# A weighted sum over gathered experts: the weight diagonals move from VectorE to ScalarE, in groups of four

## The chip, the cores and the metric

The kernel runs on one core of one Trainium2 chip. The metric is the device time of one execution in microseconds. The kernel before took 4086.78 us (median of 3 runs, 4083.04 to 4090.46). Engines are named as in the profile: PE (matrix engine), DVE (vector), ACT (activations), POOL (which issues the gathers), SP (which issues the other loads and stores).

## The reference

One layer of a decoder trunk for 1024 prompt rows and 8 sample rows of width 1024. A mixer (state space heads and gated linear attention) comes first; it is not touched. Then each row picks experts and adds a weighted sum of them. This last part is what the change concerns:

```python
top_s, pos = lax.top_k(cand, PEER_TOPK)            # 8 heads x 16 experts = 128 per row
idx = jnp.take_along_axis(cand_idx, pos, axis=-1)
g = jax.nn.softmax(top_s, axis=-1)
u = expert_down[idx]
act = jax.nn.gelu(jnp.einsum('thkd,td->thk', u, xb).astype(f32), approximate=False)
return jnp.einsum('thk,thkd->td', (g * act).astype(xb.dtype), expert_up[idx])
```

For every row there are 128 experts out of 16384; each has a down row and an up row of 1024 float32 numbers. The down row is multiplied with the input row (a dot product), a Gelu and the gate are applied, and the up row is added with this weight.

## The kernel before

The kernel has five phases in a row; the last, `experts` (L1698 on), is the one at issue. It takes the prompt rows in NT = 8 tiles of P = 128 rows, one row per partition. For a tile there are SLOTS = 128 slots, one for each chosen expert of a row. Slot k of tile n goes through five steps:

1. POOL gathers, by an indirect DMA, 128 pairs of down and up row (8 KB each, 1 MB in all) into buffer k % 8 of the ring `buf` (RING = 8; L1765). It waits for the semaphore `summed`, so for the matmuls of the slot eight before.
2. DVE waits for the landing and makes the dot products, `dot` (L1862), into column k of `dots`.
3. ACT applies the Gelu to that column, into `acts` (L1838).
4. DVE makes a 128x128 diagonal matrix, `spread_weight` (L1870): the identity times the column of `acts` times the column of `gate`. In program order the diagonal of slot k-1 comes behind the dot of slot k; the last of a tile follows its own dot.
5. PE multiplies diagonal and up rows, in two halves of 512 columns, and adds into two banks of PSUM over the whole tile (L1798). The profile shows four matmuls per slot. The last one raises `summed`.

Slots are taken in groups of four (GROUP = 4, so NG = 32 groups in a tile). Behind a group each engine runs pieces of the router for the next tile (class `Router`: projections on PE, top-16 search and numbering on DVE, copies and an Exp on ACT). The tables `PE_PIECES`, `ACT_PIECES` and `DVE_PIECES` say how many pieces follow each group: on PE one behind each of the groups 1 to 13, on DVE two to four behind most of the groups 8 to 25, four of them behind group 17. Behind the first group of a tile stands the finishing of the tile before (`Finish`): DVE reads the PSUM sum (`add`, L1662), PE waits for that reading before it starts the new sum, ACT makes the row norms.

ACT keeps a copy of the gates (`gate`) for each half of the tile. `Chain` (L79 on) is a helper: `step` lets an instruction raise a semaphore and then makes the same engine wait for it.

When all tiles are done, PE transposes the expert numbers of the 8 sample rows, and POOL gathers for them with one slot per row.

Of the kernel before, what the change touches and what calls it, by code (L numbers as in the profile page):

```python
# [25 lines left out]
P = 128  # L26
# [19 lines left out]
RING = 8  # L46
# [1651 lines left out]
def experts(g):  # L1698
# [5 lines left out]
    with ExitStack() as st:  # L1704
# [4 lines left out]
        idx, gate, h2 = sb("idx", [P, SLOTS], U32), sb("gate", [P, SLOTS]), sb("h2", [P, D])  # L1709
        dots, acts = sb("dots", [P, SLOTS]), sb("acts", [P, SLOTS])  # L1710
        diag = sb("diag", [P, RING, P])
        h2_kept, idx_kept, generated = sem("h2_kept"), sem("idx_kept"), sem("generated")
        landed = [sem(f"landed{s}") for s in range(RING)]
        dotted, gate_kept, acted = sem("dotted"), sem("gate_kept"), sem("acted")
        weighed, summed = sem("weighed"), sem("summed")

# [105 lines left out]
        def _(act):  # L1822
            A = nc.scalar.activation
            own = rt.scalar(act, 0)
            drive(own, 10)
            def tile(n, first):
                route = rt.scalar(act, n + 1)
                for q in range(NG):
                    if q in (0, NG // 2):
                        half = 0 if q == 0 else 1  # L1830
                        gs = slice(half * HALF_SLOTS, (half + 1) * HALF_SLOTS)
                        act.wait_ge(rt.gated, n * 2 + half + 1)
                        if not first:
                            act.wait_ge(weighed, n * SLOTS)
                        A(gate[:, gs], rt.gate[:, gs], ACT.Copy).then_inc(gate_kept, 1)
                    for k in range(q * GROUP, (q + 1) * GROUP):
                        act.wait_ge(dotted, n * SLOTS + k + 1)
                        A(acts[:, k:k + 1], dots[:, k:k + 1], ACT.Gelu).then_inc(acted, 1)  # L1838
                    if first:
                        drive(own, FIRST_ACT_PIECES.get(q, 0))  # L1840
                    drive(route, ACT_PIECES.get(q, 0))
                    if q == 0 and not first:
                        fin.scalar(act, n - 1, P)
# [7 lines left out]
            for b in range(NS):  # L1851
                act.wait_ge(s_dotted, b + 1)
                A(acts[:, b:b + 1], dots[:, b:b + 1], ACT.Gelu).then_inc(s_acted, 1)
            fin.scalar(act, NT, NS)

        @block.vector
        def _(dve):
            V = nc.vector

            def dot(s, row, out, sem):  # L1860
                down = buf[s][:, 0:D]
                V.scalar_tensor_tensor(out=down, in0=down, scalar=1.0, in1=row, op0=ALU.mult, op1=ALU.mult,  # L1862
                                       accum_out=out).then_inc(sem, 1)

            def spread_weight(n, k):
                if k in (0, HALF_SLOTS):
                    dve.wait_ge(gate_kept, n * 2 + 1 + k // HALF_SLOTS)
                dve.wait_ge(summed, n * SLOTS + k + 1)
                dve.wait_ge(acted, n * SLOTS + k + 1)
                V.tensor_scalar(diag[:, k % RING, :], g.ident[:], acts[:, k:k + 1], gate[:, k:k + 1],  # L1870
                                ALU.mult, ALU.mult).then_inc(weighed, 1)

# [3 lines left out]
            def tile(n, first):  # L1876
# [5 lines left out]
                for k in range(SLOTS):  # L1882
                    dve.wait_ge(landed[k % RING], n * PER + 16 * (k // RING) + 16)
                    dot(k % RING, h2[:], dots[:, k:k + 1], dotted)
                    if k:
                        spread_weight(n, k - 1)
                    if k % GROUP == GROUP - 1:
                        if k == SLOTS - 1:
                            spread_weight(n, k)
                        if first:  # L1890
                            drive(own, FIRST_DVE_PIECES.get(k // GROUP, 0))
                        drive(route, DVE_PIECES.get(k // GROUP, 0))
# [18 lines left out]
            def weigh(b):  # L1911
                dve.wait_ge(s_acted, b + 1)

                V.scalar_tensor_tensor(out=wpad[:, b, :], in0=g.eye8[:, b, :], scalar=acts[:, b:b + 1],
                                       in1=bcast(turned[:, 1, b:b + 1], [P, NS]), op0=ALU.mult,
# [86 lines left out]
```

## Time and profile before

| | |
|---|---|
| median of 3 runs | 4086.78 us |
| the profiled execution | 4083.04 us, span 4081.6 us |
| expert stage | from about 1386 us to the end |
| PE busy | 3369.3 us, 83% of the span |
| DVE busy | 2606.9 us, 64% |
| ACT busy | 666.1 us, 16% |
| POOL busy | 1318.6 us, 32% |
| mean granted PE clock | 0.931 of full speed |

The span is the time from the first to the last instruction of the profiled execution; the remaining 1.4 us lie around it. Busy shares are means over the whole program, and the stages differ, so what bounds the expert stage is read from stretches inside it. In the timelines a row begins with its start and its duration in us; "x4" means that four instructions are merged into a row; the brackets tell how long the engine sat idle before and what ended that. A dot that was "released by DMA" started when its gather had landed.

### The profile page before, as it was taken

The page shows a single profiled execution, that of the slowest core. Times are in us where ns is not written, and L with a number is a line of the kernel's source. Part 1 is how long each engine was busy: PE and PEld are TensorE (multiplying, and loading weights), DVE is VectorE, ACT ScalarE, POOL GpSimd, SP SyncE. Part 2 cuts the span into 40 slices and gives each one's busy share as a digit, 9 for nine tenths or more (in the row PEclk, how much of TensorE's full clock was granted, in tenths as well). Part 3 has the DMA queues.
Part 4 walks back from the last instruction along what each step waited for, and adds up shares of the span by engine and source line. Part 5 has one row for each costly group of instructions (what it writes and reads, how often), then busy time and mean ns, then how long its engine had stood idle before and what let it go on. Part 6 is the DMA issues. An engine that isn't in the chain of part 4 may idle for free.

```text
span 4081.6 us, 40859 instructions
## 1 busy us (share of the span) xinstructions
PE 3369.3 (83%) x11665; PEld 1847.2 (45%) x11665; DVE 2606.9 (64%) x5760; ACT 666.1 (16%) x1751; POOL 1318.6 (32%) x1251
## 2 busy tenths in 40 slices
PE   5898997469997698798788789779779888878876
PEld 1897774125554453253344335335325334434432
DVE  4541101736664588768868857967876876885785
ACT  3110112123443111111111111111111111111111
POOL 0110110500000144444444444434444444444442
PEclk8999997679999799999999999899999999999998
DMA  7332210742331699999999999999999999999997
GB/s 307 91 110 95 83 62 26 263 170 78 93 93 67 279 401 414 422 414 410 416 410 426 403 405 422 404 406 427 405 409 422 408 420 410 410 421 405 426 399 298
DMA packets 210779, 1268.45 MB, mean 311 GB/s; under 512 B 26081, under 2 KB 51305, under 8 KB 74138
## 3 DMA queue, kind: packets, MB, share of 16 engines
q0 software_dynamic: 159760, 1114.83, 65.9%
q1 hardware_dynamic: 50834, 151.67, 10.4%
q8 instruction: 54, 0.88, 0.1%
q14 instruction: 131, 1.07, 0.1%
HBM read 1218.12 MB, written 48.29 MB: 310 GB/s over the span
## 4 chain that ended last, share of the span: by engine, by line
DMA 25%; PE 21%; DVE 10%; issue 9%; POOL 1%; DVEq 0%; POOLq 0%; ACT 0%; SPq 0%
DMA e_buf<-in_experts,e_idx 25%; PE ps L1798 16%; PE ps L1528 4%; DVE e_diag L1870 1%; POOL e_buf L1765 1%; DVE r_row L1617 1%; DVE r_work L1616 1%; DVE r_top L1572 1%; DVE r_iu L1576 1%; DVE r_pos L1576 1%; DVE e_buf L1862 1%; DVE r_work L1613 1%; DVE r_work L1581 1%; DVE r_v L1572 1%; DMA e_buf<-in_experts,e_idxT 0%
## 5 line engine op out<-in xcount | busy, mean ns | idle before, releaser
L1798 PE MATMUL ps<-e_buf,e_diag 128*128 128x512 f32 x4096 | 1963.2, 627 | 456.8 <-DVE e_diag L1870 386.6
L1765 POOL DMA_INDIRECT e_buf<-in_experts,e_idx x1024 | 1164.0, 1137 | 1410.8 <-PE ps L1798 1245.2
L1862 DVE SCALAR_TENSOR_TENSOR e_buf<-e_buf,e_h 128x1024 f32<-128x1024 f32 x1024 | 1252.5, 1224 | 565.6 <-DMA e_buf<-in_experts,e_idx 549.4
L1798 PEld LDWEIGHTS ps<-e_buf,e_diag 128*128 128x128 f32 x4096 | 774.9, 198 | 1566.5 <-issue 849.7
L1838 ACT ACTIVATE e_acts<-e_dots 128x1 f32<-128x1 f32 x1024 | 206.1, 203 | 2285.9 <-DVE e_buf L1862 2285.6
L1870 DVE TENSOR_SCALAR e_diag<-ident,e_acts,e_gate 128x128 f32<-128x128 f32 x1024 | 352.9, 345 | 24.2 <-ACT e_acts L1838 23.5
L1528 PEld LDWEIGHTS ps<-r_h2T,r_wq 128*128 128x128 f32 x2304 | 269.2, 193 | 34.1 <-issue 34.1
L1528 PE MATMUL ps<-r_h2T,r_wq 128*128 128x128 f32 x2304 | 269.8, 276 | 3.1 <-DMA r_wq<-in_w_query 3.1
L856 PE MATMUL ps<-xo_w_out,xo_catT 128*128 128x512 f32 x512 | 224.6, 592 | 1.7 <-DVE xo_x L889 1.7
L74 PE MATMUL ps<-p_wth,hT_high 128*128 128x512 f32 (+1 forms) x432 | 170.6, 395 | 10.9 <-PEq L439 10.9
L76 PE MATMUL ps<-p_wth,hT_low 128*128 128x512 f32 (+1 forms) x432 | 171.1, 396 | 0.0
L75 PE MATMUL ps<-p_wtl,hT_high 128*128 128x512 f32 (+1 forms) x432 | 170.4, 395 | 0.0
L74 PE MATMUL ps<-hT_high,p_wh 128*128 128x344 f32 x480 | 154.8, 323 | 10.8 <-DVE p_wl L69 10.8
L76 PE MATMUL ps<-hT_high,p_wl 128*128 128x344 f32 x480 | 154.2, 321 | 0.0
L75 PE MATMUL ps<-hT_low,p_wh 128*128 128x344 f32 x480 | 154.2, 321 | 0.0
L856 PEld LDWEIGHTS ps<-xo_w_out,xo_catT 128*128 128x128 f32 x512 | 96.7, 190 | 117.6 <-issue 117.2
L64 DVE CAST p_wth<-p_wt 128x4096 fp32r<-128x4096 f32 x6 | 13.8, 2293 | 199.2 <-PE ps L76 190.8
L907 POOL DMA_DIRECT2D x_d<-xo_x x8 | 4.3, 541 | 408.3 <-DVE xo_x L889 408.3
L610 POOL DMA_DIRECT2D proj_d<-p_ev x54 | 31.6, 585 | 281.0 <-ACT p_ev L645 281.0
L74 PEld LDWEIGHTS ps<-hT_high,p_wh 128*128 128x128 f32 x480 | 91.0, 190 | 11.7 <-DVE p_wl L69 11.7
L74 PEld LDWEIGHTS ps<-p_wth,hT_high 128*128 128x128 f32 (+1 forms) x432 | 76.9, 178 | 34.7 <-issue 11.2
L76 PEld LDWEIGHTS ps<-hT_high,p_wl 128*128 128x128 f32 x480 | 91.1, 190 | 0.0
(352 smaller groups left out, 2825.8 us busy)
## 6 DMA issues: line engine op xcount, KB each, us to landing
m_w<-in_w_mod SPq DMA_DIRECT2D x12, 2048.0 KB, 9.2
e_buf<-in_experts,e_idx POOLq DMA_INDIRECT x1024, 11.3
p_wt<-in_w_rows SPq DMA_DIRECT2D x6, 2048.0 KB, 8.4
proj_d<-p_ev POOLq DMA_DIRECT2D x48, 256.0 KB, 2.3
x_zgv<-proj_d SPq DMA_DIRECT2D x8, 1536.0 KB
p_w<-in_w_chan SPq DMA_DIRECT2D x20, 512.0 KB, 4.2
r_wq<-in_w_query SPq DMA_DIRECT2D x4, 2048.0 KB, 14.2
xbc_d<-p_res POOLq DMA_DIRECT2D x12, 516.0 KB, 3.0
```

What stands on the lines that cost most here:

```text
L74: nc.tensor.matmul(out, lhsT[0], rhs[0], start=start, stop=False)
L75: nc.tensor.matmul(out, lhsT[0], rhs[1], start=False, stop=False)
L76: return nc.tensor.matmul(out, lhsT[1], rhs[0], start=False, stop=stop)
L856: last = g.nc.tensor.matmul(g.bank(cols, rows=rs), self.catT[:, k, 0:rs], self.w[:, k, cols * 512:(cols + 1) * 512], start=(k == 0), stop= ...
L1528: last = nc.tensor.matmul(g.bank(4 + b, cols=P, at=m * P), self.wq[:, b, k, m * P:(m + 1) * P], self.h2T[:, k, :], start=(k == 0), stop=(k ...
L1572: last = V.max(vals[:, u, first:first + 8], src(u))
L1576: last = V.max_index(idxs[:, u, first:first + 8], vals[:, u, first:first + 8], src(u))
L1765: return pool.indirect_dma_start(out=buf[s][:], out_offset=None, in_=io["experts"], in_offset=bass.IndirectOffsetOnAxis(ap=numbers, axis=0 ...
L1798: last = nc.tensor.matmul(g.bank(cols), diag[:, k % RING, :], buf[k % RING][:, D + cols * 512:D + (cols + 1) * 512], start=(k == 0), stop= ...
L1838: A(acts[:, k:k + 1], dots[:, k:k + 1], ACT.Gelu).then_inc(acted, 1)
L1862: V.scalar_tensor_tensor(out=down, in0=down, scalar=1.0, in1=row, op0=ALU.mult, op1=ALU.mult, accum_out=out).then_inc(sem, 1)
L1870: V.tensor_scalar(diag[:, k % RING, :], g.ident[:], acts[:, k:k + 1], gate[:, k:k + 1], ALU.mult, ALU.mult).then_inc(weighed, 1)
```

## The change

The diagonals are made by ACT and no longer by DVE, and the weights are computed four at a time. For a group of four slots ACT waits for all four dots, applies one Gelu to the four columns, waits for itself, makes four columns of a new tile `wts` (a Copy of `acts` scaled by `gate`), waits for itself, and then makes the four diagonals, each a Copy of the identity scaled by a column of `wts`. Each diagonal raises `weighed`, as before, after a wait for the release of its ring place. The copies of the gates go through the same chain. In the sample part only the name of a tile changes.

```diff
             def tile(n, first):
+                ch = Chain(act, wch, n * (2 + 2 * NG))
                 route = rt.scalar(act, n + 1)
                 for q in range(NG):
                     if q in (0, NG // 2):
                         half = 0 if q == 0 else 1
                         gs = slice(half * HALF_SLOTS, (half + 1) * HALF_SLOTS)
                         act.wait_ge(rt.gated, n * 2 + half + 1)
-                        if not first:
-                            act.wait_ge(weighed, n * SLOTS)
-                        A(gate[:, gs], rt.gate[:, gs], ACT.Copy).then_inc(gate_kept, 1)
+                        ch.step(A(gate[:, gs], rt.gate[:, gs], ACT.Copy))
+                    ks = slice(q * GROUP, (q + 1) * GROUP)
+                    act.wait_ge(dotted, n * SLOTS + (q + 1) * GROUP)
+                    ch.step(A(acts[:, ks], dots[:, ks], ACT.Gelu))
                     for k in range(q * GROUP, (q + 1) * GROUP):
-                        act.wait_ge(dotted, n * SLOTS + k + 1)
-                        A(acts[:, k:k + 1], dots[:, k:k + 1], ACT.Gelu).then_inc(acted, 1)
+                        last = A(wts[:, k:k + 1], acts[:, k:k + 1], ACT.Copy, scale=gate[:, k:k + 1])
+                    ch.step(last)
+                    for k in range(q * GROUP, (q + 1) * GROUP):
+                        act.wait_ge(summed, n * SLOTS + k + 1)
+                        A(diag[:, k % RING, :], g.ident[:], ACT.Copy, scale=wts[:, k:k + 1]).then_inc(weighed, 1)
...
-            def spread_weight(n, k):
-                if k in (0, HALF_SLOTS):
-                    dve.wait_ge(gate_kept, n * 2 + 1 + k // HALF_SLOTS)
-                dve.wait_ge(summed, n * SLOTS + k + 1)
-                dve.wait_ge(acted, n * SLOTS + k + 1)
-                V.tensor_scalar(diag[:, k % RING, :], g.ident[:], acts[:, k:k + 1], gate[:, k:k + 1],
-                                ALU.mult, ALU.mult).then_inc(weighed, 1)
...
                     dot(k % RING, h2[:], dots[:, k:k + 1], dotted)
-                    if k:
-                        spread_weight(n, k - 1)
                     if k % GROUP == GROUP - 1:
-                        if k == SLOTS - 1:
-                            spread_weight(n, k)
```

On DVE, in the loop over the tiles, behind the long router piece of group 17 (L1616 to L1631 are router work, L1862 is the dot, L1870 the diagonal). Before:

```order
L1616 TENSOR_TENSOR r_work<-r_work,r_inum 128x1024
L89 REGISTER_ALU
L1617 TENSOR_REDUCE r_row<-r_work 128x64
L1624 SCALAR_TENSOR_TENSOR r_num<-r_row 128x64
L1628 CAST r_idx<-r_num 128x64
L1631 TENSOR_TENSOR r_e<-r_top 128x64
L1883 REGISTER_ALU
L1862 SCALAR_TENSOR_TENSOR e_buf,e_dots<-e_buf,e_h 128x1024
L1868 REGISTER_ALU
L1870 TENSOR_SCALAR e_diag<-ident,e_acts,e_gate 128x128
```

And now, at the same place (the dot is L1866 in the changed file):

```order
L1616 TENSOR_TENSOR r_work<-r_work,r_inum 128x1024
L89 REGISTER_ALU
L1617 TENSOR_REDUCE r_row<-r_work 128x64
L1624 SCALAR_TENSOR_TENSOR r_num<-r_row 128x64
L1628 CAST r_idx<-r_num 128x64
L1631 TENSOR_TENSOR r_e<-r_top 128x64
L1879 REGISTER_ALU
L1866 SCALAR_TENSOR_TENSOR e_buf,e_dots<-e_buf,e_h 128x1024 x8
```

The diagonal behind the first dot, which is that of the last slot of the group before, has gone from this place; eight dots stand in a row.

On ACT, in the same loop, for one group of slots. Before, four Gelus of one column each (L1838):

```order
L1837 REGISTER_ALU
L1838 ACTIVATE e_acts<-e_dots 128x1
L1837 REGISTER_ALU
L1838 ACTIVATE e_acts<-e_dots 128x1
L1837 REGISTER_ALU
L1838 ACTIVATE e_acts<-e_dots 128x1
L1837 REGISTER_ALU
L1838 ACTIVATE e_acts<-e_dots 128x1
```

And now (`e_wts` are the weights, L1842 makes the diagonals):

```order
L1835 REGISTER_ALU
L1836 ACTIVATE e_acts<-e_dots 128x4 [waits m_high]
L89 REGISTER_ALU
L1838 ACTIVATE e_wts<-e_acts,e_gate 128x1 [waits m_low]
L1838 ACTIVATE e_wts<-e_acts,e_gate 128x1 x3
L89 REGISTER_ALU
L1841 REGISTER_ALU [waits m_low]
L1842 ACTIVATE e_diag<-ident,e_wts 128x128 [waits p_gts]
L1841 REGISTER_ALU
L1842 ACTIVATE e_diag<-ident,e_wts 128x128 [waits p_gts]
```

The names behind "waits" are those of semaphores whose numbers this phase uses again: m_high is the one for the dots, m_low ACT's wait for itself, p_gts the one for the release of a ring place. One Gelu, four weights and four diagonals stand where four Gelus stood, with two waits for ACT itself between them. The order on PE and POOL is as before.

## Rows read from the trace of the kernel before

**Rows 1.** The page, part 5: the costliest groups of the expert stage.

```profile
L1765 POOL DMA_INDIRECT e_buf<-in_experts,e_idx x1024 | 1164.0, 1137 | 1410.8 <-PE ps L1798 1245.2
L1862 DVE SCALAR_TENSOR_TENSOR e_buf<-e_buf,e_h 128x1024 f32<-128x1024 f32 x1024 | 1252.5, 1224 | 565.6 <-DMA e_buf<-in_experts,e_idx 549.4
L1838 ACT ACTIVATE e_acts<-e_dots 128x1 f32<-128x1 f32 x1024 | 206.1, 203 | 2285.9 <-DVE e_buf L1862 2285.6
L1870 DVE TENSOR_SCALAR e_diag<-ident,e_acts,e_gate 128x128 f32<-128x128 f32 x1024 | 352.9, 345 | 24.2 <-ACT e_acts L1838 23.5
```

**Rows 2.** Stretches: busy time of PE, PEld, DVE, ACT, POOL; clock, DMA share, GB/s.

```profile
1600.00:3900.00 2300.00, 1918.24 (x5629) 909.99 (x5628) 1720.56 (x4248) 290.84 (x1054) 1015.73 (x904) 0.95 0.99 414
2240.00:2260.00 20.00, 15.56 (x32) 6.64 (x32) 17.51 (x55) 4.51 (x12) 9.91 (x8) 0.86 0.83 323
2340.00:2360.00 20.00, 16.25 (x35) 5.56 (x34) 12.04 (x25) 1.62 (x8) 7.97 (x9) 1.00 1.01 428
2390.00:2410.00 20.00, 19.93 (x46) 9.24 (x47) 12.57 (x23) 6.81 (x14) 9.61 (x8) 0.85 0.85 321
```

**Rows 3.** Timelines of a quiet stretch: start, duration, instruction, idle time before it.

```profile
2350.10 1.23 DVE L1862 SCALAR_TENSOR_TENSOR e_buf<-e_buf,e_h 128x1024 f32<-128x1024 f32 x1 [0.96 <-DMA e_buf<-in_experts,e_idx]
...
2352.55 1.23 DVE L1862 SCALAR_TENSOR_TENSOR e_buf<-e_buf,e_h 128x1024 f32<-128x1024 f32 x1 [0.96 <-DMA e_buf<-in_experts,e_idx]
...
2353.70 0.35 DVE L1870 TENSOR_SCALAR e_diag<-ident,e_acts,e_gate 128x128 f32<-128x128 f32 x1
...
2354.11 1.98 PE L1798 MATMUL ps<-e_buf,e_diag 128*128 128x512 f32 x4 [0.47 <-DVE e_diag L1870]
...
2356.87 0.94 POOL L1765 DMA_INDIRECT e_buf<-in_experts,e_idx  x1 [1.51 <-PE ps L1798]
...
2369.73 1.22 DVE L1862 SCALAR_TENSOR_TENSOR e_buf<-e_buf,e_h 128x1024 f32<-128x1024 f32 x1 [0.96 <-DMA e_buf<-in_experts,e_idx]
```

**Rows 4.** PE's timeline: runs of matmuls behind gaps of different length.

```profile
2260.10 2.41 PE L1798 MATMUL ps<-e_buf,e_diag 128*128 128x512 f32 x5 [1.99 <-DVE e_diag L1870]
...
2390.07 16.88 PE L1798 MATMUL ps<-e_buf,e_diag 128*128 128x512 f32 x32 [10.20 <-DVE f_y L1662]
...
2528.92 3.68 PE L1798 MATMUL ps<-e_buf,e_diag 128*128 128x512 f32 x4 [2.36 <-DVE e_diag L1870]
```

**Rows 5.** Timelines of DVE and POOL at the dip in mid-tile.

```profile
2232.83 1.23 DVE L1862 SCALAR_TENSOR_TENSOR e_buf<-e_buf,e_h 128x1024 f32<-128x1024 f32 x1 [0.90 <-DMA e_buf<-in_experts,e_idx]
...
2234.24 1.22 DVE L1616 TENSOR_TENSOR r_work<-r_work,r_inum 128x1024 f32<-128x1024 f32 x1
...
2242.16 0.34 DVE L1870 TENSOR_SCALAR e_diag<-ident,e_acts,e_gate 128x128 f32<-128x128 f32 x1
...
2246.87 1.79 POOL L1765 DMA_INDIRECT e_buf<-in_experts,e_idx  x1 [8.09 <-PE ps L1798]
...
2247.77 0.34 DVE L1870 TENSOR_SCALAR e_diag<-ident,e_acts,e_gate 128x128 f32<-128x128 f32 x1
...
2248.97 1.10 POOL L1765 DMA_INDIRECT e_buf<-in_experts,e_idx  x1 [0.30 <-issue]
...
2252.98 1.23 DVE L1862 SCALAR_TENSOR_TENSOR e_buf<-e_buf,e_h 128x1024 f32<-128x1024 f32 x1 [1.35 <-DMA e_buf<-in_experts,e_idx]
```

**Rows 6.** ACT's groups and timeline by shape; a gather's time from issue to landing.

```profile
L1554 ACT ACTIVATE r_qT<-ps 128x512 f32<-128x512 f32 x36 | 21.0, 583 | 32.6 <-PE ps L1528 32.6
...
L1564 ACT ACTIVATE r_e<-r_e 128x64 f32<-128x64 f32 x18 | 4.6, 256 | 15.6 <-DVE r_e L1631 15.4
...
2249.57 0.29 ACT L1838 ACTIVATE e_acts<-e_dots 128x1 f32<-128x1 f32 x2
...
DMA to landing us min/median/max: 5.3/11.3/21.4
```

**Rows 7.** The timeline at the end of the prompt tiles.

```profile
4032.07 1.23 DVE L1862 SCALAR_TENSOR_TENSOR e_buf<-e_buf,e_h 128x1024 f32<-128x1024 f32 x1 [1.29 <-DMA e_buf<-in_experts,e_idx]
...
4037.25 0.22 PE L1810 MATMUL ps<-ident,r_num 8*128 8x8 f32 x1
```

More of the change, by code:

```diff
@@ L1709, in experts @@
         idx, gate, h2 = sb("idx", [P, SLOTS], U32), sb("gate", [P, SLOTS]), sb("h2", [P, D])
-        dots, acts = sb("dots", [P, SLOTS]), sb("acts", [P, SLOTS])
+        dots, acts, wts = sb("dots", [P, SLOTS]), sb("acts", [P, SLOTS]), sb("wts", [P, SLOTS])
         diag = sb("diag", [P, RING, P])
@@ L1713, in experts @@
         landed = [sem(f"landed{s}") for s in range(RING)]
-        dotted, gate_kept, acted = sem("dotted"), sem("gate_kept"), sem("acted")
-        weighed, summed = sem("weighed"), sem("summed")
+        dotted, wch, weighed, summed = sem("dotted"), sem("wch"), sem("weighed"), sem("summed")
         idxT, turned = sb("idxT", [P, NS], U32), sb("turned", [P, 2, NS])
@@ L1852, in _ @@
                 act.wait_ge(s_dotted, b + 1)
-                A(acts[:, b:b + 1], dots[:, b:b + 1], ACT.Gelu).then_inc(s_acted, 1)
+                A(wts[:, b:b + 1], dots[:, b:b + 1], ACT.Gelu).then_inc(s_acted, 1)
             fin.scalar(act, NT, NS)
@@ L1912, in weigh @@
                 dve.wait_ge(s_acted, b + 1)
-                V.scalar_tensor_tensor(out=wpad[:, b, :], in0=g.eye8[:, b, :], scalar=acts[:, b:b + 1],
+                V.scalar_tensor_tensor(out=wpad[:, b, :], in0=g.eye8[:, b, :], scalar=wts[:, b:b + 1],
                                        in1=bcast(turned[:, 1, b:b + 1], [P, NS]), op0=ALU.mult,
```

## The prediction, made before the changed kernel was run

> **What bounds the kernel now.** I read the page first, then busy time by stretches, then the timelines of a quiet stretch and of two disturbed ones. The change touches only the last stage, the experts: 1024 slots (8 tiles of 128), each with one gather of 1 MB, one dot product on DVE, one Gelu on ACT, one diagonal on DVE, four matmuls on PE. It runs from 1386 us to the end. The page shows DVE with 1252.5 + 352.9 us in dots and diagonals, ACT with 206.1 us of Gelus, and DVE waiting 549.4 us for gathers [rows 1]. Neither of the two is the limit. The stretches tell what is: from 1600 to 3900 us the DMA engines are 0.99 busy and move 414 GB/s; in an undisturbed stretch they move 428, and DVE is busy for only 12.0 of 20 us and ACT for 1.6 [rows 2]. A dot starts every 2.45 us there, each ended by its gather's landing [rows 3]. So a tile cannot take less than 128 x 2.45 = 314 us, whoever makes the diagonals; it takes about 329.
>
> Most of the rest is other transfers and two dips per tile: from 2240 to 2260 us the engines move 323 GB/s, from 2390 to 2410 us 321 [rows 2]. Against 428 that is 20 x (1 - 323/428) = 4.9 us and 5.0 us of transfer time lost. The second is the tile boundary (PE waits 10.20 us for the reading of the previous sum [rows 4]). The first comes from DVE: after dot 71 of the tile (counted from 0; 2232.83) it runs 6.9 us of router work from 2234.24 on, and only after this and dot 72 does it make the diagonal of slot 71, at 2242.16. So the gather into that buffer is issued at 2246.87, and its dot can start 6.1 us later [rows 5].
>
> **Can the ring of eight buffers still keep the DMA engines fed?** This is the question the change puts. A buffer's turn takes 8 x 2.45 = 19.6 us. Now a gather is issued 12.86 us before its dot (2356.87 to 2369.73), and the buffer was held 6.77 before that (from 2350.10): to the end of the next slot's dot (2.45 + 1.15), to the start of its matmuls behind the diagonal (0.41), the matmuls (1.98), and 0.78 until POOL issues [rows 3].
>
> After the change the first slot of a group of four waits for the other three dots: 3 x 2.45 = 7.35. Then, from the last dot's start: 1.27 until the Gelu starts (a dot's 1.23 and a little), 0.20 for it, the four 128x1 copies (two such ACTs take 0.29 together, so 0.20 + 3 x 0.1 = 0.5), two waits on itself of about 0.05, and the first 128x128 diagonal. No row shows that shape on ACT; 128x64 takes 0.26 and 128x512 0.58 [rows 6], so 0.26 to 0.58, and I take 0.31, near the smaller shape. With 0.06 until PE starts that is 2.4. With 1.98 + 0.77 the hold is 7.35 + 2.4 + 2.75 = 12.5, and 7.0 to 7.1 us are left for the gather (6.0 if everything uncertain on ACT is at its upper end). What does a gather need when nothing queues ahead of it? The shortest in the trace is 5.3, and 6.1 is what it took at the dip behind a longer issue of 1.79 instead of 0.94 [rows 5, 6]. So it fits, with 0.9 to 1.7 to spare. The second to fourth slots follow at 1.72 a slot, since five matmuls take 2.41 and four 1.98, so one more 0.43 [rows 3, 4]; that is less than 2.45, and they have more room. ACT's own load is small: per group 0.2 + 0.5 + 4 x about 0.26 = 1.9 of 9.8 us.
>
> **Terms, for the whole stage.**
> - Freed DVE time, 352.9 us: worth nothing by itself, since DVE waits for landings anyway. Router pieces on DVE do delay the dots: 4.7 for four dots plus the piece has to fit in 9.8, the 6.9 us piece does not fit, and the next longest, about 5, just does.
> - PE's clock. PE now works 4 x 1.72 + 0.26 = 7.1 us and then stands for 2.7. After a gap of 2.36 four matmuls took 3.68 instead of 1.98, after a gap of 1.99 five took 2.41, which is the high rate [rows 4]. A group that starts at the low rate (1.2 GHz) holds its first slot 1.7 longer, which is 0 to 0.8 beyond the room. Thirteen of a tile's 32 groups have router matmuls behind them that fill the gap; of the other 19 I let six start slow, at 0.2: 8 x 6 x 0.2 = +10. Bounds: 0, and 8 x 19 x 0.8 = +120.
> - The middle dip. Slot 71 is no longer held by the router piece, its gather goes out about 3 us earlier and lands on time. But slot 72 is released only after dots 72 to 75: last dot at about 2244.3, PE at 2246.7, issue at 2249.5 (2251.2 at the slow clock), against 2248.97 for the same buffer now [rows 5]. I take -0.5 a tile, -4; bounds -4.9 and +2 a tile, -39 to +16.
> - The tile boundary. PE waits there for four dots and the reading of the sum, both before and after; DVE does three diagonals less before it, 3 x 0.34, but the fourth dot's landing takes most of that back. ACT's finishing work for the previous tile stands between its groups 0 and 1, and meanwhile PE has group 0 to do (32 matmuls took 16.88 there [rows 4], so 16 about 8.4). Taken as 0; bounds -0.5 and +1.5 a tile.
> - The end. Now the last dot starts at 4032.07, and PE is done and transposes at 4037.25 [rows 7]; the sample rows' gathers wait for that, a chain with nothing beside it. After: last dot + 2.4 + 7.1 = 4041.6, or 4043.3 at the slow clock. +4.4 to +6.1; I take +5.
> - The start of the stage: the ninth gather waits for four dots instead of one, still ahead of the queue of eight: +1 (0 to +3).
> - ACT's table loads stay as many. The waits added on ACT have only ACT's router pieces behind them; each of these is needed by PE or DVE a group or more later.
>
> Sum: +10 - 4 + 0 + 5 + 1 = +12. The profiled execution took 4083.04 with a span of 4081.6, so it goes to about 4095; the median of the runs shown is 3.7 above it, and I forecast 4098.
>
> A rule that speaks for the other side: a gather's issue takes POOL 1137 ns on the mean, but 0.94 in the quiet stretch, where it lies over no diagonal; the one of 1.79 at 2246.87 lies over the diagonal at 2247.77 [rows 1, 3, 5]. The Trainium skill, "SBUF — State Buffer", section "SBUF: two separate sides", says that a DVE operation in a two-port mode locks GpSimd out of its port, so that it cannot write descriptors for its DMAs. By that rule, the trace agrees, removing the diagonals from DVE speeds every issue. I have used it nowhere in the sum; with a saturated queue an earlier issue brings nothing, at the dips it would bring up to 0.85 per gather.
>
> **Rivals.**
> - Faster. The middle dip mostly closes, because slot 71 is released in time and issues take 0.94: half of 39 us saved, -20, with the end's +5 and the start's +1: -14, time 4073. For it: the dip's cause [rows 5]. Against it: grouping moves the delay from slot 71 to slot 72.
> - No difference to be told. Room of 1.7 is enough even for slow starts: -4 + 5 + 1 = +2, up to +8: time 4089.
> - Much slower: the ring runs dry in most turns. One mechanism: ACT's chain or PE's slow start makes the first slot of a group late. It decides from the point where the hold passes 19.6 - 5.3 to 6.1 = 13.5 to 14.3. If ACT's shapes are at the upper end (0.27 more for the diagonal, 0.3 more for the copies, 0.2 for its waits and register work) and half of the groups start slow, 16 of 32 groups a tile lose 0.6 to 0.9 each: 8 x 16 x 0.6 = +77, up to +115, and +6 at the end and the start. Time about 4170 to 4208. For it: PE's 2.7 us gaps. Against it: both must come together.
> - The change does not do what it says: diagonals would wait on ACT for something else (the release of the ring's slot). That release is eight slots back, long past; 3 in 100, counted with the much slower one.
>
> **How the numbers follow.** A measurement of this kernel tells 0.2%, 8 us. The forecast case (+4 to +25, so 4091 to 4112) 0.47, the much slower one 0.16, no difference 0.22, faster 0.15. The forecast case reaches a little below +8, so slower 0.57, same 0.28, faster 0.15. The range goes from the faster case, 4073, to 4145, leaving out the far end of the slow rival.
>
> **What would show it.** Right: DMA busy at 0.98 to 0.99 over 1600 to 3900; gathers landing 7 to 9 us after issue instead of 11 to 13; PE runs of 16 matmuls with gaps near 2.7; mean gather issue near 0.95 us; the transposes starting 9.6 to 11.3 us after the last dot's start instead of 5.2. Granted clock below 0.95 and more runs of PE behind a gap would show the clock term. Wrong: DVE's wait for gathers growing by more than the time it has gained (352.9) points to the slow rival; 420 GB/s over the stretch to the faster one.

## The result: slower by 6.5%, far outside the range

The changed kernel takes 4351.11 us (median of 5 runs, 4346.67 to 4356.64), the kernel before 4086.46 on the same occasion (5 runs, 4083.04 to 4090.46): the ratio is 1.065, with a 95% interval of 1.0636 to 1.0664. The forecast was 4098 with a range up to 4145. The direction was right, by terms that are small beside what came. The size was not: +265 us where +12 stood, and even the "much slower" rival, which names the mechanism, ended at 4208.

The page of the kernel after, part 5; columns as in [rows 1]:

```profile
L1797 PE MATMUL ps<-e_buf,e_diag 128*128 128x512 f32 x4096 | 2045.7, 658 | 628.3 <-ACT e_diag L1842 627.7
L1866 DVE SCALAR_TENSOR_TENSOR e_buf<-e_buf,e_h 128x1024 f32<-128x1024 f32 x1024 | 1247.7, 1226 | 1098.7 <-DMA e_buf<-in_experts,e_idx 1084.2
L1764 POOL DMA_INDIRECT e_buf<-in_experts,e_idx x1024 | 1200.1, 1172 | 1612.2 <-PE ps L1797 1411.0
L1836 ACT ACTIVATE e_acts<-e_dots 128x4 f32<-128x4 f32 x256 | 52.6, 205 | 2087.6 <-DVE e_buf L1866 2087.5
L1842 ACT ACTIVATE e_diag<-ident,e_wts 128x128 f32<-128x128 f32 x1024 | 327.2, 390 | 25.8
L1838 ACT ACTIVATE e_wts<-e_acts,e_gate 128x1 f32<-128x1 f32 x1024 | 218.6, 284 | 10.1 <-ACT e_acts L1836 2.2
```

Set it against [rows 1]. DVE has lost its 352.9 us of diagonals, a dot costs the same (1226 against 1224 ns), and DVE's wait for gathers has grown from 549.4 to 1084.2: by 535, more than the time it gained. This is the sign that the prediction named for the slow rival. Landed gathers don't pile up behind a busy engine: over slots 256 to 1015 a landed one waits 0.42 us on the mean for its dot, where it was 0.83 before, and ACT sits idle for 2087.6 us before its Gelus.

Busy time by stretches after (PE, PEld, DVE, ACT, POOL; clock, DMA share, GB/s), which answers to the first row of [rows 2]:

```profile
1600.00:3900.00 2300.00, 1819.00 (x5033) 877.96 (x5032) 1385.97 (x3119) 578.84 (x1977) 956.61 (x826) 0.89 0.95 376
```

The transfers run at 376 GB/s instead of 414. The stage moves the same gathers, so it must take 414/376 = 1.10 times as long: of some 2650 us that is 268, all of the loss. So the question is only why the gathers are issued too late to keep the DMA engines full.

The timeline of a group after, where [rows 3] are before:

```profile
2337.89 1.22 DVE L1866 SCALAR_TENSOR_TENSOR e_buf<-e_buf,e_h 128x1024 f32<-128x1024 f32 x1 [1.77 <-DMA e_buf<-in_experts,e_idx]
...
2345.78 1.23 DVE L1866 SCALAR_TENSOR_TENSOR e_buf<-e_buf,e_h 128x1024 f32<-128x1024 f32 x1 [1.71 <-DMA e_buf<-in_experts,e_idx]
...
2347.05 0.20 ACT L1836 ACTIVATE e_acts<-e_dots 128x4 f32<-128x4 f32 x1 [5.55 <-DVE e_buf L1866]
...
2347.28 0.85 ACT L1838 ACTIVATE e_wts<-e_acts,e_gate 128x1 f32<-128x1 f32 x4
...
2348.25 1.28 ACT L1842 ACTIVATE e_diag<-ident,e_wts 128x128 f32<-128x128 f32 x4
...
2348.70 8.83 PE L1797 MATMUL ps<-e_buf,e_diag 128*128 128x512 f32 x16 [3.77 <-ACT e_diag L1842]
...
2352.59 1.23 DVE L1866 SCALAR_TENSOR_TENSOR e_buf<-e_buf,e_h 128x1024 f32<-128x1024 f32 x1 [0.27 <-DMA e_buf<-in_experts,e_idx]
...
2353.16 1.48 POOL L1764 DMA_INDIRECT e_buf<-in_experts,e_idx  x1 [6.50 <-PE ps L1797]
```

The first slot's dot starts at 2337.89, the fourth's at 2345.78, its matmuls at 2348.70, and POOL can issue the next gather into that buffer only at 2353.16. The buffer is held for 15.3 us here; before, it was 6.77. PE begins this group at the low clock (8.83 us for 16 matmuls, where the next group at 2360.36 took 7.13), and POOL has sat idle for 6.50 us with nothing it may issue.

I averaged this over the stage (slots 256 to 1015), worked out from the issues and landings in each trace, for the first slot of each four. "Held" runs from the landing to the issue of the next gather into that buffer, "under way" from issue to landing; together they are one turn of the ring. The last three rows are experiments told below. (In the trace of the kernel after one landing record of buffer 0 is missing; its landings are taken as the last record before the dot.)

```
                         held us   under way us   turn us   (turn - 20.7) x 128   measured
before                    10.0        10.7          20.7
after                     14.7         7.9          22.6        +243                +265
grouped in fours, DVE     13.8         8.1          21.9        +154                +165
slot by slot, ACT          8.4        12.0          20.4         -38                 -43
groups of two, ACT        10.2        10.3          20.5         -26                 -35
```

The stage has 1024/8 = 128 turns, and the turn times that gives the loss of every kernel here within 25 us. A stage is made of its turns, so this only says that the loss is spread over all of it; what the table adds is how a turn is split. In the kernel after, the hold of the first slot has grown by 4.7 us; 2.8 of it came out of the time under way, and 1.9 went into the turn. The table also sets right a number of [rows 3]: 6.77 was the hold in a quiet stretch, from the dot on; the mean over the stage, from the landing on and with router pieces and tile boundaries, is 10.0.

### The profile page after: what moved, and what is told of

Read it like the earlier page. It is cut to its first block, busy times and chain, and to the rows that moved or that the text cites. A ratio compares the mean times of both kernels' runs of the same rounds, so it can differ in the third digit from the quotient of the medians.

```text
span 4345.3 us, 39670 instructions
## 1 busy us (share of the span) xinstructions
PE 3465.6 (80%) x11665; PEld 1919.4 (44%) x11665; DVE 2356.5 (54%) x4736; ACT 1058.9 (24%) x3031; POOL 1357.3 (31%) x1251
## 4 chain that ended last, share of the span: by engine, by line
PE 27%; DMA 25%; issue 8%; ACT 3%; POOL 3%; DVE 3%; POOLq 0%; ACTq 0%; DVEq 0%; SPq 0%
DMA e_buf<-in_experts,e_idx 25%; PE ps L1797 23%; PE ps L1528 4%; POOL e_buf L1764 3%; ACT e_wts L1838 2%; DVE e_buf L1866 2%; ACT e_diag L1842 1%; ACT e_acts L1836 1%; DMA e_buf<-in_experts,e_idxT 0%; DVE r_row L1617 0%; DVE r_work L1616 0%; DMA r_wq<-in_w_query 0%; POOLq L58 0%; DVE r_work L1613 0%; PE ps L1815 0%
## 5 line engine op out<-in xcount | busy, mean ns | idle before, releaser
L1797 PE MATMUL ps<-e_buf,e_diag 128*128 128x512 f32 x4096 | 2045.7, 658 | 628.3 <-ACT e_diag L1842 627.7
L1866 DVE SCALAR_TENSOR_TENSOR e_buf<-e_buf,e_h 128x1024 f32<-128x1024 f32 x1024 | 1247.7, 1226 | 1098.7 <-DMA e_buf<-in_experts,e_idx 1084.2
L1764 POOL DMA_INDIRECT e_buf<-in_experts,e_idx x1024 | 1200.1, 1172 | 1612.2 <-PE ps L1797 1411.0
L1797 PEld LDWEIGHTS ps<-e_buf,e_diag 128*128 128x128 f32 x4096 | 843.1, 211 | 1759.6 <-issue 999.9
L1836 ACT ACTIVATE e_acts<-e_dots 128x4 f32<-128x4 f32 x256 | 52.6, 205 | 2087.6 <-DVE e_buf L1866 2087.5
L1842 ACT ACTIVATE e_diag<-ident,e_wts 128x128 f32<-128x128 f32 x1024 | 327.2, 390 | 25.8
L1838 ACT ACTIVATE e_wts<-e_acts,e_gate 128x1 f32<-128x1 f32 x1024 | 218.6, 284 | 10.1 <-ACT e_acts L1836 2.2
L64 DVE CAST p_wth<-p_wt 128x4096 fp32r<-128x4096 f32 x6 | 13.8, 2292 | 199.1 <-PE ps L76 190.7
L645 ACT ACTIVATE p_ev<-ps 128x512 f32<-128x512 f32 (+1 forms) x54 | 32.3, 598 | 280.2 <-PE ps L76 280.2
```

Of the source, the lines that this page charges most:

```text
L645: nc.scalar.activation(evs[n % 6][0:rs, :], g.bank(n % 6, rows=rs), func).then_inc(tevac, 1)
L1764: return pool.indirect_dma_start(out=buf[s][:], out_offset=None, in_=io["experts"], in_offset=bass.IndirectOffsetOnAxis(ap=numbers, axis=0 ...
L1797: last = nc.tensor.matmul(g.bank(cols), diag[:, k % RING, :], buf[k % RING][:, D + cols * 512:D + (cols + 1) * 512], start=(k == 0), stop= ...
L1836: ch.step(A(acts[:, ks], dots[:, ks], ACT.Gelu))
L1838: last = A(wts[:, k:k + 1], acts[:, k:k + 1], ACT.Copy, scale=gate[:, k:k + 1])
L1842: A(diag[:, k % RING, :], g.ident[:], ACT.Copy, scale=wts[:, k:k + 1]).then_inc(weighed, 1)
```

## The experiments

The theory: the hold for four dots, not ACT, starves the ring, since a buffer released that late leaves too little lead for its gather. It is A in the recorded expectations, which name their rivals beside it: ACT as a slower place for the diagonals (B), ACT's longer chain (C), and PE's clock (D), which fell from 0.95 to 0.89; E and F come with the later runs. Ratios are against the kernel before, run beside each on the same chip.

### Grouping alone, and ACT alone

The first takes the kernel before, diagonals on DVE, and only groups them in fours. The second takes the changed kernel, diagonals on ACT, and only removes the grouping.

```diff
--- the kernel before, grouped
-                    for k in range(q * GROUP, (q + 1) * GROUP):
-                        act.wait_ge(dotted, n * SLOTS + k + 1)
-                        A(acts[:, k:k + 1], dots[:, k:k + 1], ACT.Gelu).then_inc(acted, 1)
+                    ks = slice(q * GROUP, (q + 1) * GROUP)
+                    act.wait_ge(dotted, n * SLOTS + (q + 1) * GROUP)
+                    A(acts[:, ks], dots[:, ks], ACT.Gelu).then_inc(acted, 1)
...
-                    if k:
-                        spread_weight(n, k - 1)
                     if k % GROUP == GROUP - 1:
-                        if k == SLOTS - 1:
-                            spread_weight(n, k)
+                        for j in range(k - GROUP + 1, k + 1):
+                            spread_weight(n, j)
--- the kernel after, slot by slot
...
+                        act.wait_ge(dotted, n * SLOTS + k + 1)
+                        ch.step(A(acts[:, k:k + 1], dots[:, k:k + 1], ACT.Gelu))
+                        ch.step(A(wts[:, k:k + 1], acts[:, k:k + 1], ACT.Copy, scale=gate[:, k:k + 1]))
                         act.wait_ge(summed, n * SLOTS + k + 1)
```

> The kernel before with grouping alone: one Gelu on ACT for the four dots of a group, and then four diagonals on DVE; nothing moves to ACT. Theory A (the ring: a buffer of a group's first slot is held until the fourth dot, and a gather needs about 8.2 us between issue and landing while the ring is short of work): hold = 7.35 for three more dots + 1.27 + 0.2 + 0.1 + 0.4 for the diagonal + 2.75 for matmuls and release = 12.1, plus about 0.7 for slow starts of PE; a turn of eight slots is then 21.0 us against 22.3 in the changed kernel, 128 turns, so 4351 - 166 = about 4185. Theory B (the move to ACT costs the time): about the time before, 4087. Theory C (only ACT's long chain matters): close to 4087 too.

> The changed kernel without grouping: ACT makes Gelu, weight and diagonal for each slot as soon as its dot is there. Theory A: the hold is 1.27 + 0.2 + 0.07 + 0.28 + 0.07 + 0.45 + 2.75 = 5.1 us, 1.7 less than in the kernel before, so the DMA engines are kept full and the dip in mid-tile shrinks: 4055 to 4085. Theory B (the move to ACT costs the time): 4200 or more, ACT being busy 1.2 us per slot.

Grouping alone, on DVE: 4249.88 (4235.78 to 4255.8), ratio 1.0411 (1.0394 to 1.0429). ACT alone: 4042.25 (4039.22 to 4045.76), ratio 0.9901 (0.9884 to 0.9917), faster than both kernels. So ACT as the place of the diagonals is not what costs: 165 us of the 265 come with the grouping and no ACT diagonal at all, more than the 100 that the theory gave it, and the single version came out below its expectation. The stretch of the grouped DVE version, and below it that of the single one on ACT:

```profile
1600.00:3900.00 2300.00, 1856.19 (x5263) 903.09 (x5262) 1646.61 (x4022) 155.76 (x369) 1005.88 (x858) 0.92 0.98 390
```

```profile
1600.00:3900.00 2300.00, 1943.71 (x5685) 927.25 (x5684) 1522.05 (x3449) 924.00 (x2880) 1118.47 (x918) 0.95 1.00 419
```

The other 101 us come with the move of a grouped chain to ACT. In the grouped DVE version the same step of the timeline reads:

```profile
2347.28 1.22 DVE L1862 SCALAR_TENSOR_TENSOR e_buf<-e_buf,e_h 128x1024 f32<-128x1024 f32 x1
...
2348.55 0.20 ACT L1838 ACTIVATE e_acts<-e_dots 128x4 f32<-128x4 f32 x1 [10.56 <-DVE e_buf L1862]
2348.79 1.11 DVE L1870 TENSOR_SCALAR e_diag<-ident,e_acts,e_gate 128x128 f32<-128x128 f32 x4 [0.27 <-ACT e_acts L1838]
...
2349.19 7.13 PE L1798 MATMUL ps<-e_buf,e_diag 128*128 128x512 f32 x16 [1.89 <-DVE e_diag L1870]
```

From the last dot's start to PE it takes 2349.19 - 2347.28 = 1.91 us; in the kernel after, 2348.70 - 2345.78 = 2.92. One microsecond more in every turn is 128 us if all of it counts. On the mean over the stage this step takes 2.36 and 3.19 us, and the hold 13.8 and 14.7 (table above).

Why the single version wins is seen in its timeline:

```profile
2350.58 1.23 DVE L1863 SCALAR_TENSOR_TENSOR e_buf<-e_buf,e_h 128x1024 f32<-128x1024 f32 x1 [1.20 <-DMA e_buf<-in_experts,e_idx]
2350.75 1.87 POOL L1764 DMA_INDIRECT e_buf<-in_experts,e_idx  x1 [1.71 <-PE ps L1797]
...
2353.02 1.23 DVE L1863 SCALAR_TENSOR_TENSOR e_buf<-e_buf,e_h 128x1024 f32<-128x1024 f32 x1 [1.21 <-DMA e_buf<-in_experts,e_idx]
...
2354.85 0.40 ACT L1839 ACTIVATE e_diag<-ident,e_wts 128x128 f32<-128x128 f32 x1
...
2358.06 0.94 POOL L1764 DMA_INDIRECT e_buf<-in_experts,e_idx  x1 [0.56 <-issue]
```

The buffer of the dot at 2353.02 is refilled from 2358.06, after 5.04 us. Before, it was 6.77, since DVE made a slot's diagonal only behind the next slot's dot [rows 3]. On the mean over the stage the hold of the first slots falls from 10.0 to 8.4. So the wait for the next dot, which is gone, was worth more than ACT's three instructions cost.

### PE's clock

Eighteen matmuls of 128x128 that nothing uses fill PE's gap behind each group that has no router matmuls.

```diff
+                        if k // GROUP not in PE_PIECES:
+                            for _ in range(18):
+                                nc.tensor.matmul(g.bank(2, cols=P), g.ident[:], g.ident[:], start=True, stop=True)
```

> The changed kernel with 18 small matmuls of no use (128x128, into a free bank) behind each group that has no router matmuls, so that PE's gaps shrink from about 3 to 1 us and the clock stays high. Theory A with the clock as a part of it: the first slot's hold falls by what slow starts cost, some 0.7 to 1.0 us on the mean, so 90 to 130 us less, about 4240. Theory D (slow clock is the main cause): near 4110. If the clock does not matter: 4351.

4335.03 (4333.8 to 4336.47), ratio 1.0616 (1.0599 to 1.0634), with the granted clock over the stretch up at 0.98:

```profile
1600.00:3900.00 2300.00, 2179.59 (x9611) 1352.29 (x9610) 1386.15 (x3121) 583.39 (x1995) 979.71 (x830) 0.98 0.97 378
```

The clock was lifted above that of the kernel before, and the transfers stayed at 378 GB/s; the expectations of a larger gain failed. But this run doesn't measure what the clock costs, because the added matmuls took the place of the gap and more. PE's timeline has them at L1805, 36 for the 18 of the program:

```profile
2345.68 7.03 PE L1797 MATMUL ps<-e_buf,e_diag 128*128 128x512 f32 x16
2352.55 4.18 PE L1805 MATMUL ps<-ident 128*128 128x128 f32 x36
2356.57 7.03 PE L1797 MATMUL ps<-e_buf,e_diag 128*128 128x512 f32 x16
```

PE has no gap left here, and a group comes every 2356.57 - 2345.68 = 10.89 us, which by itself is a turn of 21.8. Over the stage the first slot's matmuls became 0.49 us shorter (2.12 for 2.61), and PE started them 0.63 later after the last dot (3.82 for 3.19); the hold stayed (14.8 for 14.7), and so did the turn of 22.6. So 16 us is what was left of the gain, not the price of the clock.

The trace of the kernel after gives a bound. There 76 of 190 groups begin at the low clock, and the 16 matmuls of a group take 8.00 us on the mean where 7.13 is the high rate. If each of these 0.87 us went into the turn, that would be 128 x 0.87 = 111 of the 265 us; this is an estimate of the most that it can be, and D needed 241. The low clock comes with PE's gaps and so with the grouping, and acts by lengthening the hold. Its own share, between nothing and 111, was not isolated.

### What a gather needs

The disputed quantity by itself: gathers of the same shape with nothing else. All computation is left out, so the output isn't the reference's; one run, 64 gathers each with 1, 2, 3, 4, 5, 6 and 8 in flight, the next one issued when the oldest has landed.

```diff
+            for depth in (1, 2, 3, 4, 5, 6, 8):
+                start = n
+                for _ in range(N):
+                    m = n - depth
+                    if m >= start:
+                        wait_apart(pool, landed[m % RING], 16 * (m // RING + 1))
...
+                    pool.indirect_dma_start(out=buf[n % RING][:], out_offset=None, in_=io["experts"],
...
```

> Gathers alone: POOL issues the same 1 MB gathers (distinct rows, no other engine works), 64 each with 1, 2, 3, 4, 5, 6 and 8 in flight; all else is left out. Theory A: with 8 down to 4 in flight one gather lands every 2.45 us; with 3 about 2.6, with 2 about 3.3 to 4, with 1 about 6. So a gather needs 8 us and not 5.3 between issue and landing before the DMA engines are full. The rival (a strict queue, in which a gather lands 2.45 us behind the one before as soon as 5.3 us have passed since its issue): 2 in flight give 2.65, 3 give 2.45.

Stretches of the trace inside the seven parts, in that order (POOL's busy time, clock, DMA share, GB/s):

```profile
20.00:400.00 380.00, 53.38 (x57) 1.00 0.44 157
440.00:640.00 200.00, 54.47 (x59) 1.00 0.85 308
660.00:820.00 160.00, 51.31 (x55) 1.00 0.98 362
850.00:990.00 140.00, 52.32 (x56) 1.00 1.01 422
1012.00:1150.00 138.00, 51.51 (x55) 1.00 1.01 418
1180.00:1310.00 130.00, 49.11 (x53) 1.00 1.01 422
1345.00:1465.00 120.00, 45.63 (x49) 1.00 1.01 422
```

One gather of 1.049 MB at a time moves 157 GB/s, so one every 6.7 us (5.92 of that from issue to landing, as the mean of the part). Two in flight give 308, three 362, four 422, and more give no more. From issue to landing the median is 5.9 us with one and with two in flight, 8.0 with three, 9.2 with four. The shortest time of a single gather, on which I had built "it fits", is the time at 157 to 308 GB/s. Note the row with three: the DMA share is 0.98 there, hardly below that of four, while the rate is 14% lower. The share of busy time can't tell a full queue from a nearly full one; the GB/s can.

This can be held against the kernels. From each trace I counted for what share of the time (slots 256 to 1015) how many gathers were under way, weighted the rates above with these shares (422 for four and more), and set the result against what the gathers of that stretch moved:

```
                         at most three under way   estimate GB/s   moved GB/s
before                            14%                  412            406
after                             62%                  372            371
grouped in fours, DVE             56%                  381            385
slot by slot, ACT                  6%                  418            412
groups of two, ACT                15%                  412            411
in fours, longer chain            69%                  363            365
```

The number under way alone gives the rate of every kernel within 6 GB/s (moved: the gathers alone, without the other transfers that the views count). That is what ties the loss to the ring.

### Groups of two

The changed kernel with `k0` in steps of two: one Gelu, two weights and two diagonals.

```diff
-                    ks = slice(q * GROUP, (q + 1) * GROUP)
-                    act.wait_ge(dotted, n * SLOTS + (q + 1) * GROUP)
...
+                    for k0 in range(q * GROUP, (q + 1) * GROUP, 2):
+                        act.wait_ge(dotted, n * SLOTS + k0 + 2)
```

> The changed kernel with groups of two on ACT instead of four. Theory A (a buffer may be held 19.6 us less the 9.2 that a gather takes with four in flight, so about 10.4): the first slot of a pair is held 2.45 + 1.27 + 0.2 + 0.1 + 0.37 + 0.1 + 0.45 + 2.75 = 7.7 us, within the room, so 4042 to 4060, like the version without groups. Theory E (every grouping costs in proportion to the slots waited for, a third of the 309 us between groups of four and none): about 4145.

4050.64 (4041.89 to 4058.85), ratio 0.9907 (0.9884 to 0.993), with 418 GB/s. The hold is 10.2 against 8.4 slot by slot (table above), and the gathers are still under way for 10.3, above the 9.2 of four in flight. The cost of grouping is not in proportion to the group: it sets in between two and four (three was not run).

### A longer chain, in fours and in pairs

If the lead is what is short, a delay of ACT's chain must cost much with groups of four and little with groups of two. Three copies of the identity that nothing uses go between the Gelu and the weights:

```diff
+                    for j in range(3):
+                        A(spare[:, j, :], g.ident[:], ACT.Copy)
```

> The changed kernel (groups of four) with three 128x128 copies of no use between the Gelu and the weights of each group, so that every hold is about 0.9 us longer (four such copies in a row take 1.28). Theory A: the ring has no room left, so the delay is paid in every one of the 128 turns of the ring: + 115, 4465. Theory F (ACT's load in sum counts, not its place): + 256 x 0.9 = 230 at the most, or nothing if ACT's idle time takes it.

> The same delay of 0.9 us in the version with groups of two, where it comes 512 times instead of 256. Theory A: the hold of the first slot goes from 7.7 to 8.6 us, still within the room of 10.4, so the time changes by less than 10 us from 4051. Theory F (load): twice as many delays cost more than in the run before this.

ACT's timeline of one group, with the copies on the second row:

```profile
2345.28 0.20 ACT L1837 ACTIVATE e_acts<-e_dots 128x4 f32<-128x4 f32 x1 [5.96 <-DVE e_buf L1869]
...
2345.52 0.71 ACT L1839 ACTIVATE e_spare<-ident 128x128 f32<-128x128 f32 x3
...
2346.13 0.84 ACT L1841 ACTIVATE e_wts<-e_acts,e_gate 128x1 f32<-128x1 f32 x4
...
2347.08 1.28 ACT L1845 ACTIVATE e_diag<-ident,e_wts 128x128 f32<-128x128 f32 x4
```

The diagonals start 1.80 us after the Gelu instead of 1.20 (2348.25 - 2347.05), so the delay is 0.60, not the 0.9 expected. In fours: 4389.63 (4383.44 to 4395.09), ratio 1.0761 (1.0742 to 1.0779), so 39 us more than the kernel after by the medians, 45 by the ratios (these two ran on another chip). In pairs: 4060.85 (4053.99 to 4067.53), ratio 0.9956 (0.9939 to 0.9973), so 10 us more by the medians, 20 by the ratios, which is more than the 10 that the theory allowed. Pairs have twice as many delays and lose less: that is against F, by which they would cost more, and for the theory.

The size in fours is not what the theory says: 39/0.60 = 65 to 45/0.60 = 75 us per microsecond, little more than half of the 128 that stand if every turn pays. The trace shows where the rest went. The first slot's hold grew from 14.69 to 15.47 us, the time under way fell from 7.93 to 7.55, and the turn rose from 22.63 to 23.02 only. From the grouped DVE version to the kernel after, the hold grew from 13.75 to 14.69, the time under way fell from 8.08 to 7.93, and the turn rose from 21.86 to 22.63: 0.77 x 128 = 99, the 101 us. Why a longer hold is taken out of the time under way in one case and out of the turn in the other stays open.

### The middle dip, and how far the single version goes

The long router piece at mid-tile was moved one group earlier (`DVE_PIECES`: 3 and 3 behind the groups 16 and 17), in the kernel before and in the single version; then, in the latter, DVE also reads the old sum behind the first dot of a tile and not the fourth.

```diff
-DVE_PIECES = {8: 2, 9: 3, 11: 2, 12: 3, 13: 2, 14: 2, 15: 2, 16: 2, 17: 4, 19: 4, 20: 4, 21: 3, 22: 3, 23: 3,
+DVE_PIECES = {8: 2, 9: 3, 11: 2, 12: 3, 13: 2, 14: 2, 15: 2, 16: 3, 17: 3, 19: 4, 20: 4, 21: 3, 22: 3, 23: 3,
...
-                    if k == GROUP - 1 and not first:
+                    if k == 0 and not first:
```

> The kernel before with the router work on DVE spread otherwise: three pieces behind group 16 and three behind group 17 instead of two and four, so that the longest stretch is about 4.5 us instead of 6.9. If that stretch causes the dip in mid-tile, up to 4.9 us a tile come back: 4050 to 4070. If the dip has another cause: 4085.

> The version without groups on ACT, with the same spreading of the router pieces as in the run before this. If that version gained its 43 us in the same dip, little is left to gain: 4030 to 4042. If its gain lies elsewhere, the two add up: about 4015.

> As the run before this, and DVE reads the previous tile's sum behind the first dot of a tile instead of the fourth. PE's wait at the tile boundary ends up to three dots earlier; one or two us a tile, 8 to 16 us: 4015 to 4030. If DVE must wait there for PE's last matmuls anyway: no difference to the run before.

Before with moved pieces: 4076.23 (4072.13 to 4082.06), ratio 0.9979 (0.9968 to 0.9989): the dip [rows 5] is worth about 10 us to be had this way, not the 39 that I had as its full size, and less than the 4050 to 4070 expected. The dip itself is mostly gone: from 2240 to 2260 us the trace has 420 GB/s for 323, though 388 in the 20 us before. Single with moved pieces: 4040.26 (4038.47 to 4043.05), ratio 0.9888 (0.9872 to 0.9905). With the early reading as well: 4044.79 (4041.98 to 4048.81), ratio 0.9901 (0.9884 to 0.9917). The three single versions can't be told apart, so moving the pieces and the early reading add nothing to the gain of the single version. With transfers at 419 GB/s against the 422 of gathers alone, there is little left in the ring.

## Why the prediction was wrong, point by point

**What bounds the kernel: held.** In the kernel before, gathers near the full rate set the pace, and no engine is the limit. That the freed DVE time is worth nothing by itself was not tried alone; in the single version, which gains 1%, DVE waits 795.0 us for gathers, where it waited 549.4, so most of it did turn into waiting.

**What a gather needs when nothing queues ahead: the step that failed.** I took 5.3 to 6.1 us from the shortest landing and from one gather at the dip [rows 5, 6], and set it against the 7.0 left. But a ring that gives each gather only that long has two or three in flight (5.3 to 6.1 over 2.45), and the depth measurement shows what they carry: 308 and 362 GB/s, with four needed for 422 at 9.2 us. The gather's time alone is a latency; whether the ring keeps up is a matter of rate. Put right, the deciding point of the slow rival is a hold of about 19.6 - 9.2 = 10.4 us, not 13.5 to 14.3, and my own forecast hold of 12.5 was already past it. The runs agree as far as they go: holds of 10.2 and 10.6 (pairs, without and with the delay) kept 418 GB/s, one of 13.8 did not, and nothing between was run. The same rows would have allowed this: [rows 3] have a gather issued 12.86 us before its dot, so about five of 2.45 in flight at the rate of 428, and no row showed that rate with fewer.

The Trainium skill, "DMA: Bandwidth & Descriptors", section "Measured (HBM→SBUF, 128 partitions, SWDGE, issued from GpSimd)", lists 6.15 us and 341 GB/s for a transfer of 1 MB and 425 for 16 MB. By that rule a lone 1 MB transfer can't hold the full rate, which the depths show too: 157 with one in flight. The two figures of that row differ, as 1.049 MB in 6.15 us is 170 GB/s; the run has 1.049 MB in 5.92 us, which is 177, so it bears out the time and not the 341.

**The hold: under-sized by 2.2.** 12.5 was predicted from the dot on; the first slots of the stage have 14.7 from the landing on, 13.7 from the dot on. By parts, as means over these 190 slots: 1.03 from the landing to the dot, which the sum left out; 7.00 to the fourth dot (7.35 predicted); 3.19 from there to PE (2.4); 2.61 for the four matmuls (1.98), as 76 of the 190 start at the low clock; 0.86 to the issue (0.77). On ACT's part the four copies take 0.85 and not 0.5, the diagonal 0.39 and not 0.31. I read 0.1 per further copy off a merged row of two Gelus [rows 6]; it is 0.19. That is some 0.4 of the 0.8; the rest is PE's start behind the diagonal, 0.71 after the diagonal's start on the mean where 0.37 stood. The Trainium skill has the ACT sizes: "ScalarE: Activation LUTs", section "What ACT_TABLE_LOAD costs", gives 186 ns and 0.833 per element with 93 more for each operand read through a pointer, and an overlap of 93 between neighbours. An estimate by these figures is 280 ns for a copy at a pitch of 187 and 386 for a diagonal; the trace agrees, with medians of 281 and 387:

```profile
L1842 ACT ACTIVATE e_diag<-ident,e_wts x1024: 384/387/403, 1408.9 to 4292.3; 128x128 f32<-128x128 f32 x171
```

**The rivals.** "Much slower" is what happened, with a chance of 0.16. Its argument against itself, that slow ACT shapes and slow PE starts must come together, rested on the wrong deciding point. The grouped DVE version has no ACT shapes at all and lost 165 us; slow starts it had, in 65 of 190 groups, so that they weren't needed isn't shown. In the kernel after, both came. Its price was low by its own terms too: 12.5 + 0.77 + 1.7 = 15.0 passes the point of 13.5 by 1.5 us, not 0.9: 8 x 16 x 1.5 = 192 instead of 115. "Faster" (the dip closes) and "no difference" rested on the same spare room that did not exist.

**The terms.** PE's clock had +10 with bounds of 0 and 120, from six slow starts in a tile's 32 groups. The stage has 76 in 190, so 13 of 32, and with no room in the ring each of them counts: the estimate above allows up to 111. The term's size is not isolated, but its count was half of what came, and the room that it was measured against was not there. The end had +4.4 to +6.1. In the kernel after, the timeline there reads:

```profile
4288.93 1.22 DVE L1866 SCALAR_TENSOR_TENSOR e_buf<-e_buf,e_h 128x1024 f32<-128x1024 f32 x1 [1.21 <-DMA e_buf<-in_experts,e_idx]
...
4291.85 10.09 PE L1797 MATMUL ps<-e_buf,e_diag 128*128 128x512 f32 x16 [4.43 <-ACT e_diag L1842]
...
4301.87 0.22 PE L1809 MATMUL ps<-ident,r_num 8*128 8x8 f32 x1
```

From last dot to transposes it takes 12.94 us, against 5.18 in [rows 7]: +7.8, because the last group began at the low clock and took 10.09 where 7.13 is the high rate, 3.0 more instead of the 1.7 that stood for a slow start. The dip and the boundary can't be read by themselves once the ring is short everywhere. The sum had no term for a longer turn in every group, and that is 243 of the 265.

**The signs.** Gathers were to land 7 to 9 us after issue: the median is 9.2, so that sign nearly came, and it speaks for the failure as much as for the forecast: the first slots of the groups have 7.9 on the mean (table above), less than four in flight take. The runs of 16 matmuls and the granted clock below 0.95 (0.89) came. DMA busy at 0.98 to 0.99 did not (0.95), nor did a mean issue near 0.95 us (1.172), nor the transposes 9.6 to 11.3 us after the last dot's start (12.94).

## What to carry to other kernels

Before a change that lets buffers go later, in batches, work out how many transfers stay in flight and what rate that number carries, not whether one transfer's shortest time fits into the gap. For a ring of N buffers at pace p, N x p minus the hold should cover the landing time at full rate (here 9.2 us with four in flight), not that of a lone one (5.9); here 10.6 us of hold still passed and 13.8 did not. Moving work to an idle engine paid here, 1% in the single version; batching it in fours, to save instructions on an engine with time to spare, turned that into a loss of 6.5%.

## What the runs showed of the hardware

**A dot holds back a gather's issue.** I had put the long issues on the diagonals that they lie over [rows 5]. They did not vanish with the diagonals: the mean went from 1137 to 1172 ns, and to 1229 in the single version, though the median of all three is 946 or 947. With gathers alone it is 937:

```profile
L1955 POOL DMA_INDIRECT e_buf<-in_experts,e_idx x448 | 419.6, 937 | 1058.5 <-DMA e_buf<-in_experts,e_idx 1029.1
```

Look at the rows above. The issue at 2353.16 starts while a dot runs (2352.59 to 2353.82) and ends at 2354.64, 0.82 after the dot's end. The one at 2350.75 in the single version starts inside a dot that runs until 2351.81 and ends at 2352.62, 0.81 after it. In the kernel before, the gather of 1.79 at 2246.87 [rows 5] lies over a dot from 2246.62:

```profile
2246.62 1.22 DVE L1862 SCALAR_TENSOR_TENSOR e_buf<-e_buf,e_h 128x1024 f32<-128x1024 f32 x1
```

That dot ends at 2247.84, and the issue at 2248.66, again 0.82 later. Over all issues that start inside a dot (395 before, 506 after) the median of this distance is 0.82 in both traces; most others take 0.94 to 0.95. So the issue waits for the dot, up to about 1 us, and an issue that is under way when a dot starts is not disturbed (median 0.94). The router's TENSOR_TENSORs of 128x1024, which read two tiles, do the same: 62 issues before start inside one, and their median distance to its end is 0.82 too. A diagonal does not: 63 issues start inside one and no dot, with a median of 0.94. The Trainium skill, "SBUF — State Buffer", section "SBUF: two separate sides", says that the port shared by DVE and GpSimd is an exclusive lock for the whole instruction, and names DVE operations with two inputs in SBUF beside the two-port modes, these only against a GpSimd operation that reads SBUF. The dot has two such inputs, and the gather reads its row numbers from the tile `e_idx`; the traces agree with that half of the rule, while I had used the other half and taken one row as its confirmation, which it was not: with the diagonals gone, the issues got no faster. What it costs in all wasn't tried.
